# Two issuing engines for the weight stream in a one-layer decoder step

**Profile.** The page is one execution under the profiler, slowest core; times in us unless marked ns, Lnnn a source line. Parts: engine busy times, 40 slices in busy tenths (PEclk is TensorE's granted clock), DMA queues, the critical chain, the costliest instruction groups (busy, mean ns, idle before and its releaser), DMA issues.

```text
span 1086.6 us, 12656 instructions; the slowest of 8 cores (1083.5 to 1086.6 us)
## 1 busy us (share of the span) xinstructions
PE 963.2 (89%) x4664; PEld 611.4 (56%) x4664; DVE 745.8 (69%) x956; ACT 615.3 (57%) x828; POOL 101.2 (9%) x117
## 2 busy tenths in 40 slices
PE   4667879998899887989998896999999999999997
PEld 1135555564476554656664563666666666666664
DVE  1334454332468475748778877999999999997875
ACT  1312222113467464646663766888878888866763
POOL 3000001000200270030003200000001000000000
PEclk9968889999999998989999998999999999999999
DMA  9999999999999999999999999999999999999997
GB/s 280 325 345 338 334 341 336 335 343 340 322 341 344 302 328 340 343 327 332 345 339 332 340 341 337 336 338 343 328 336 346 333 339 341 330 344 334 338 343 242
DMA packets 51776, 361.33 MB, mean 333 GB/s; under 512 B 7033, under 2 KB 7299, under 8 KB 8111
## 3 DMA queue, kind: packets, MB, share of 16 engines
q1 hardware_dynamic: 48928, 352.88, 95.9%
q0 software_dynamic: 2784, 7.62, 2.2%
q10 hardware_dynamic: 2, 0.01, 0.0%
HBM read 359.29 MB, written 1.20 MB: 332 GB/s over the span
## 4 chain that ended last, share of the span: by engine, by line
DMA 38%; PE 36%; DVE 17%; ACT 4%; issue 2%; POOL 1%; DVEq 0%; ACTq 0%; POOLq 0%
DMA raw<-in_weights 35%; DVE wlo L1687 12%; PE Y L456 8%; PE Y L458 7%; PE Y L457 7%; DMA bias_cols<-in_b_cols 3%; ACT whi L1285 3%; DVE t L1570 2%; PE M L694 2%; PE S L694 2%; PE S L456 1%; PE S L457 1%; PE S L458 1%; PE Y L710 1%; PE Y L712 1%
## 5 line engine op out<-in xcount | busy, mean ns | idle before, releaser
L1687 DVE TENSOR_TENSOR wlo<-raw,whi 128x1024 fp32r<-128x1024 f32 x480 | 583.6, 1258 | 167.2 <-ACT whi L1285 157.9
L1285 ACT CAST whi<-raw 128x1024 fp32r<-128x1024 f32 x480 | 488.7, 1050 | 284.9 <-DMA raw<-in_weights 259.1
L456 PE MATMUL Y<-whi,hMh 128*97 128x512 f32 x672 | 275.7, 410 | 31.7 <-DVE wlo L1687 31.2
L458 PE MATMUL Y<-wlo,hMh 128*97 128x512 f32 x672 | 268.0, 399 | 0.0
L457 PE MATMUL Y<-whi,hMl 128*97 128x512 f32 x672 | 267.3, 398 | 0.0
L456 PEld LDWEIGHTS Y<-whi,hMh 128*97 128x97 f32 x672 | 110.8, 165 | 101.1 <-DVE wlo L1687 58.5
L458 PEld LDWEIGHTS Y<-wlo,hMh 128*97 128x97 f32 x672 | 110.8, 165 | 47.6
L457 PEld LDWEIGHTS Y<-whi,hMl 128*97 128x97 f32 x672 | 111.1, 165 | 41.7 <-issue 0.8
L694 PE MATMUL M<-raw,cZ 128*32 128x512 f32 (+1 forms) x480 | 67.7, 592 | 19.3 <-DMA raw<-in_weights 19.3
L694 PE MATMUL S<-raw,cZ 128*32 128x512 f32 (+1 forms) x352 | 47.8, 592 | 13.2 <-DMA raw<-in_weights 13.2
L949 POOL TENSOR_TENSOR f_sb<-t,t 128x388 f32<-128x388 f32 x11 | 22.7, 2062 | 322.1 <-DVEq L1574 322.1
(11 more groups left out here) (369 smaller groups left out, 998.7 us busy)
## 6 DMA issues: line engine op xcount, KB each, us to landing
raw<-in_weights SPq DMA_DIRECT2D x336, 1024.0 KB, 17.6
xW<-in_xW POOLq DMA_DIRECT2D x4, 1024.0 KB, 24.0
x<-in_xN POOLq DMA_DIRECT2D x1, 512.0 KB, 9.6
k_s<-in_k_cache POOLq DMA_DIRECT2D x1, 390.0 KB, 12.1
v_s<-in_v_cache POOLq DMA_DIRECT2D x1, 384.0 KB, 14.3
out_y<-mg SPq DMA_DIRECT2D x3, 128.0 KB, 2.3
vn<-in_w_pool_grp POOLq DMA_DIRECT2D x2, 128.0 KB, 8.6
counts<-in_counts POOLq DMA_DIRECT2D x1, 194.0 KB, 16.2
```

The source lines that it names most:

```text
L456: pe.matmul(dst, xh, hi, start=first, stop=False, skip_group_check=True)
L458: return pe.matmul(dst, xh, lo, start=False, stop=last, skip_group_check=True)
L1285: act.copy(whi[m % HI], raw[n % RAW]).then_inc(w_hi, 1)
L1687: dve.tensor_tensor(wlo[n % RAW], raw[n % RAW], whi[m % HI], ALU.subtract).then_inc(w_lo, 1)
```

**Starting point.**

| | before |
|---|---|
| time, median of 3 runs | 1095.62 us (1088.83 to 1096.91) |
| the profiled execution: its time, its span | 1088.38 us, 1086.6 us |
| TensorE matmul busy | 963.2 us (89%) |
| VectorE busy | 745.8 us (69%) |
| ScalarE busy | 615.3 us (57%) |
| read from HBM, mean rate | 359.29 MB, 332 GB/s |
| packets of the hardware queue q1 | 352.88 MB, 95.9% of the 16 DMA engines' span |
| packets of the software queue q0 | 7.62 MB, 2.2% |
| granted TensorE clock, mean of each core | 0.954 to 0.968 |
| chain that ended last: DMA, PE, DVE, ACT | 38%, 36%, 17%, 4% |

**Computes.**

```
mod = (silu(c) @ w_ada + b_ada)                        # w_ada 2048 x 12288
h   = RMSNorm(x) * (1 + mod[1]) + mod[0]
q, k, v, p, gb, gc, hc, gates = split(h @ w_in)
br_a, br_b, br_c = pooling, short convolution, dilated attention, each @ its w_*_br
merged = sum_i sigmoid(gate_i) * br_i
x  = x + mod[2] * RMSNorm(merged @ w_o)
h2 = RMSNorm(x) * (1 + mod[4]) + mod[3]
u  = causal_dwconv3(h2 @ w_up)                         # w_up 2048 x 11264
f  = (gelu(u_gate) * u_val) @ w_down                   # w_down 5632 x 2048
y  = x + mod[5] * RMSNorm(f)
```

**Modification.**

`ACT_TRANSFERS` is the range 1, 3, 5, ..., 199: every second transfer ahead of the first feed-forward unit, 100 of the 336. SyncE leaves these out and issues the others. ScalarE issues 1, 3, 5 and 7 as its first instructions. It issues each later transfer m after the cast (or the place) of chunk 2m - 9 in its walk over the chunks, ahead of other steps hung on that chunk, with the same wait on `w_used` that SyncE had. From transfer 200 on SyncE issues all. Ring, order of use, and arithmetic stay.

```diff
+ACT_TRANSFERS = range(1, STREAM.index(("up", 0, 0)) // 2, 2)
...
+    def weight_pair(m):
+
+        return a["weights"][:, 2 * m * CW:(2 * m + 2) * CW].rearrange("p (i n) -> p i n", i=2)
...
     def sync_program(sp):
         sp.dma_start(cT, a["cT"]).then_inc(c_in, 16)
         for m in range(NCH // 2):
+            if m in ACT_TRANSFERS:
+                continue
             slot = m % (RAW // 2)
             if 2 * m >= RAW:
                 sp.wait_ge(w_used, 2 * m - RAW + 2)
-            pair = a["weights"][:, 2 * m * CW:(2 * m + 2) * CW].rearrange("p (i n) -> p i n", i=2)
-            sp.dma_start(raw2[slot], pair).then_inc(raw_in[slot], 16)
+            sp.dma_start(raw2[slot], weight_pair(m)).then_inc(raw_in[slot], 16)
...
     def scalar_program(act):
...
+        def transfer(m):
+            if 2 * m >= RAW:
+                act.wait_ge(w_used, 2 * m - RAW + 2)
+            act.dma_start(raw2[m % (RAW // 2)], weight_pair(m)).then_inc(raw_in[m % (RAW // 2)], 16)
+
+        for m in ACT_TRANSFERS:
+            if 2 * m < RAW:
+                transfer(m)
+            else:
+                after(2 * m - RAW + HI + 2, transfer, m)
```

**After the run.** New time over old: 1.0109, so slower.

The changed kernel takes 1105.05 us (median of 10 runs, 1098.51 to 1131.03) beside 1092.65 us for the kernel before (10 runs): ratio 1.0109, 95% interval 1.0079 to 1.0139, so slower by about 1%, clear of the noise. In the profiled executions the cores' spans went from 1083.5 to 1086.6 us (mean 1085.1) to 1090.5 to 1098.3 us (mean 1094.2), 9.1 us more in the mean.

A forecast was written before the change was run, and what follows sets the result against it. The prediction took the DMA engines to bound the kernel where the change acts, counted no gain from a second queue and 2 us lost at the start: 1095.6 + 2, about 1097 us, range 1085 to 1112.

The forecast's parts named there:

- What bounds it: Where the change acts: DMA engines bind, 0.99 busy at 328 to 337 GB/s; a second issuing engine counted as no gain.
- ACT's issue time: First 650 us: 100 issues on ACT at 0.53 us each, some 53 us, which finds room beside ACT's other work.
- No starving later: ACT's later issue places leave some 5 transfers in flight in place of 5.7, over 15 us of work: no starving.
- The start, the step that failed: At the start: constants land perhaps 10 to 15 us later, mostly hidden by four more ring transfers; counted 2 us.
- The way to the other side that the prediction named: Late constants leave the ring full and ACT's waits hold back its transfers: 12 us at the start, 1112 us in all.
- a few us in the gates: In the gates: a few us from ACT's waits holding back its transfers, part of the slower case of 1112 us.
- slower by over 1%: Whole kernel: outcome slower by over 1%, chance 0.25, beside 0.60 for within 1% and 0.15 for faster by over 1%.

**Why the prediction held in the steady part and failed in the start.**

**The cause of the measured outcome.** In the first 60 us three queues share the DMA engines in place of two: ACT's and SyncE's weights, and GpSimd's 4.2 MB of xW with nine constants behind it. From 8 to 30 us GpSimd's queue moved 1.96 MB on the slowest core in place of 3.38, at the same total rate (330 GB/s, 332 before). GpSimd's data come later, and TensorE, which needs the constants before it takes chunk 12, goes on at 59.7 us in place of 45.5 (means of the cores). It frees no further ring slots meanwhile. 14 transfers may start without it, and ACT had not issued the last of them, because ACT itself waited for TensorE at that place in its walk. So the transfers run out, and the DMA engines fall to 110 GB/s between 60 and 70 us where they moved 342. In a kernel whose DMA engines are 0.99 busy almost everywhere this is not made up: 3.2 MB behind at 100 us, 9.5 us at 336 GB/s, against 9.1 us more in the mean span. With SyncE issuing the first 17 transfers and ACT its other 92, the mean span was 1084.8 us (1085.1 before). With only the eight early transfers on ACT the kernel took 1099.29 us, ratio 1.0089. That places the cause in the start. With four of these eight back on SyncE, either four, the constants were 10.2 or 6.3 us late in place of 14.2 and the ratio was 0.9999 or 1.0005. How the 9 us divide between GpSimd's late data and ACT's late issues was not measured: with three of ACT's issues earlier the ratio was 1.0089, with the constants ahead of xW it was 1.0094, and each edit made other data of GpSimd's queue later. Both at once was not tried, nor a start without GpSimd's load.

**What bounds it.** The prediction said that the DMA engines do, at 0.99 busy, and that a second issuer moves no more bytes a second. Right: with 92 transfers on ACT's queue, all but the eight of the start, the stretches from 100 to 1000 us have 329 to 339 GB/s as means of the cores, and before they had 327 to 338. The Trainium skill, page "DMA: Bandwidth & Descriptors", section "Issuing engines are not separate DMA queues", says that transfers of all issuers end on the same 16 DMA engines and interleave there, so that only issue time is saved. The trace agrees: q1 and q10 together take 95.3% of the 16 engines' span, q1 alone took 95.9%.

**ACT's issue time.** The prediction took 0.53 us for one issue, from GpSimd, and held that ACT has room for it. The size was too large, mostly: single issues on ACT last 0.33 to 0.38 us (the four at its start took 2.54 us together). That there is room was right: the same 92 issues cost nothing.

**No starving later.** The prediction held that ACT's later place in its walk leaves about five transfers in flight and costs nothing. Right from transfer 17 on, as the 92 later transfers show. In the start it was wrong: transfer 13 waited for ACT until 66.97 us on the slowest core, and the engines had run dry at about 58. One transfer is 3.1 us of work at 336 GB/s, so this may be up to a third of the cost (my estimate). It can't be had back alone: with transfer 13 issued at 43.78 us, GpSimd's data came later still, and the kernel took 1098.06 us, ratio 1.0089.

**The start, the step that failed.** The prediction gave the constants 10 to 15 us of delay, and TensorE's first use of them came 14.2 us later. It then said that the ring can take four more transfers meanwhile, "so most is hidden", and counted 2 us. What may be issued meanwhile (14 transfers in all, 19.3 MB with the data of the other queues) lasts only until about 62 us, in the changed kernel until 58 to 60 us, as transfer 13 waited for ACT. And TensorE has to use chunks 12 and 13 after the constants before SyncE may issue again: on the slowest core the transposes came at 59.7 us and SyncE's next issue at 65.4 us, 5.7 us later. Before, the same steps took 3.6 us (46.80 to 50.38 us), at a granted clock of 1.00 from 45 to 50 us. After, TensorE had stood idle for 9.7 us, and the granted clock was 0.50 from 55 to 60 us and 0.58 from 60 to 65 us. A delay of 6 or 10 us (4 of the 8 early transfers on ACT) was in fact nearly hidden: ratios 1.0005 and 0.9999. One of 14 us was not, and cost 9 us of mean span. The term was 2 us and measured 9. The way to the other side that the prediction named, late constants with a full ring and 12 us at the start, is the one that happened. It had it at 1112 us with a few us in the gates, which did not come.

**The number.** 1105.05 us lies in the range, but the outcome that the prediction held likeliest, within 1% (0.60), did not come; slower by over 1% had 0.25. Part of the nearness is luck: the sum started from 1095.6 us, the median of three runs, and ten runs of the same kernel have 1092.65 us. By the medians the change cost 12.4 us where 2 us were forecast.

**The rest.** The difference of the medians is 12.4 us, the difference of mean spans 9.1. The cores' spans also lie further apart after the change (7.8 us from first to last, 3.1 before). What spreads them I did not test.

**What to carry to other kernels.**

When a kernel is bound by its DMA engines, a second issuing engine is a second share against every other queue, so look first at what small or late-needed data travels beside the stream, and who stops the stream until it lands. Such a delay costs little until the ring's free slots run out and much after that (here 6.3 and 10.2 us of delay cost 1.3 and 2.0 us of mean span, 14.2 us cost 9.1): work out that moment in megabytes (slots that may be issued, plus the other queues' bytes, over the rate), and put the new wait beside it with the steps that lie between. A test that moves half of the suspected load can come out at zero on both halves while the whole costs, so test the whole as well.

**What the runs showed of the hardware that was not expected.**

- One queue's landing slows with each further busy queue, at the same total rate. xW's last square, and with it 4.2 MB, came at about 37 us beside one weight queue and at about 49.6 us beside two. From 8 to 30 us the two queues before sent 531 and 532 packets, and the three queues after sent 357, 356 and 358. The Trainium skill, page "DMA: Bandwidth & Descriptors", section "Queues, rings and completion order", says that each DMA engine takes turns between the queue rows that have work, a packet at a time. The trace agrees, packet for packet. By bytes GpSimd's part is less, 46% and 27%, because its packets were smaller in this stretch (6.4 and 5.5 KB in the mean, those of the weights 7.4).
- Small data are slow on this queue: the constants after xW needed another 9 to 10 us (square at 49.89 us, TensorE on at 59.72 us on the slowest core). In that time GpSimd's queue sent 268 packets with 0.11 MB in all, while the two weight queues sent 381 packets with 2.74 MB. Ahead of xW the constants had landed by 31 us, and xW's first square then started at 36.9 us in place of 25.2.
- Beside the kernel with three transfers issued earlier, the kernel before was timed on the same chip, and there both show a lower granted TensorE clock: 0.90 to 0.93 in nearly every core, where the other profiles show mostly 0.95 to 0.97. So the lower clock goes with the chip and not with the edit. It cost no time that shows: the kernel before took 1088.1 us there, and 1089.09 and 1090.92 us beside the other experiments, which fits a kernel that waits for DMA.
